# Differential attention: the two scaled maps of a head added on GpSimd before turning and the value product

## Chip, cores and metric

The kernel runs on one core of one Trainium2 chip. The metric is the device time of one execution in microseconds (us). Each figure for it is a median over runs; the profile is that of a separate, single execution.

## What is computed

A first block of two layers works on 512 tokens of width 1024. Each layer is half a feed-forward, a token mixer of three kinds of attention, and another half feed-forward. A second block with retention and gated linear attention follows. The change concerns the mixer's attention alone, and in it the differential heads. Cut to what matters:

```python
def diff_attention(q, k, v, lam):
    ...
        s = jnp.einsum('bqhmd,bkhmd->bhmqk', qb, k).astype(jnp.float32) * scale
        s = jnp.where(kpos[None, :] <= qpos[:, None], s, NEG)
        p = jax.nn.softmax(s, axis=-1)
        a = p[:, :, 0] - lam * p[:, :, 1]
        return jnp.einsum('bhqk,bkhd->bqhd', a.astype(v.dtype), v)
```

There are four differential heads (`DIFF_H`), each with two maps m = 0 and 1 of 32-wide queries and keys and one 64-wide value. Beside them the mixer has four latent-attention heads ("mla", one map each) and eight sparse-attention heads ("nsa"), each with a selected ("slc") and a window ("win") map; a compressed map ("cmp") of all eight is handled by itself.

## The kernel before

Everything is written out by engine, with semaphores; each engine has its own `attention(layer)` function. The attention of a layer goes over four query tiles of 128 rows in the order `TILE_AT = (3, 0, 2, 1)`. Tile i sees (i + 1) x 128 keys, so n = 512, 128, 384 and 256 in this order. Within a tile there are `UN` = 14 steps, one for each unit of `UNIT_MAPS`. A unit is a pair of maps: two units of latent attention (steps 0 and 1), four of differential attention (steps 2 to 5), eight of sparse attention (steps 6 to 13). Before the change a differential unit holds the same map m of two heads, h and h + 1. All 56 units of a layer are numbered t or u through the tiles.

What happens to unit u, in the order of its way:

- In step u, TensorE makes the scores of both maps into two of four PSUM banks (L3365) and adds the causal mask with an identity product (L3367). It waits there for the exponentials of unit u - 2, which used the same banks.
- VectorE takes both row maxima (L2409). ScalarE takes the exponentials into `probs`, a ring of three units, and their sums (L1458). Ahead of that it waits until unit u - 3, which holds the same ring place, has been turned.
- In step u + 1, VectorE takes the reciprocals of the sums (L2423), and GpSimd multiplies each map by its reciprocal and by a factor: 1 for latent maps and for m = 0 (L962), the negative lambda in `lam_stats` for m = 1 (L960), a gate for sparse maps (L958). GpSimd does this in place and gives `probs_ready` once a unit.
- In step u + 3 (`X_LAG`), TensorE turns each map, 128 keys at a time, into bank 4 (first map, slot 0) and bank 5 (second map, slot 1) (L3396). ScalarE copies slot 0 to `probs_t` (L1448), VectorE slot 1 (L2418). `probs_t` is double buffered.
- In step u + 4 (`O_LAG`), TensorE multiplies the turned maps by the values (L3437) and gives `o_done`. For a differential head the products of m = 0 and m = 1 accumulate in the same PSUM place, so the difference of the maps is formed there.

An f32 product is recorded as two matmuls, a turn as one. In a tile of n keys, a differential unit therefore has 2 n / 128 turn records and 4 n / 128 value-product records.

Work of other kinds lies between the steps on the same queues. The compressed map is made in steps 1 to 6: its softmax is on VectorE and ScalarE, GpSimd scales it behind the unit of step 3 (L968), TensorE turns it in step 6 into bank 4 (L3403), and VectorE copies it out (L2390). `TURN_ORDER` lists who uses bank 4 in which order: a turn into it waits (`first_turn_read`) until the turn listed before it has been read. In the `ADA_STEPS` of each tile TensorE also makes products for the second block (L3460). Their weights come by SyncE's queue into `ada_raw`, a ring of three loads of 512 KB of which one such step takes two; a load is issued when TensorE has read its place (L860). VectorE copies the result to `diff_rows`, TensorE turns it in the step after (L3383), and VectorE adds it to `mod` (L2428). In step 10 the differential outputs of the tile are squared, in step 11 summed over the head for their norm.

## Time and profile before

| what | before |
|---|---|
| median of 3 runs | 3585.42 us (3579.69 to 3586.85) |
| profiled execution, its span | 3577.6 us |
| profiled execution, time around the span | not given by the page |
| TensorE busy | 3496.6 us, 98% |
| VectorE, ScalarE, GpSimd busy | 1683.2, 1484.3, 1522.5 us |
| mean granted TensorE clock | 0.993 |

The profiled execution is one by itself. Its span goes from its first to its last instruction, and the page gives no other time of it; the runs' times stand beside it. PE is TensorE's matmul stream, DVE is VectorE, ACT is ScalarE, POOL is GpSimd, SP is SyncE. Busy time counts instructions that run and not those that wait. Matmuls are pipelined: the record of one lasts into the next, so that their durations add up to more than the time they take.

### The profile page before, as it was taken

The page shows a single profiled execution, that of the slowest core. Times are in us where ns is not written, and L with a number is a line of the kernel's source. Part 1 is how long each engine was busy: PE and PEld are TensorE (multiplying, and loading weights), DVE is VectorE, ACT ScalarE, POOL GpSimd, SP SyncE. Part 2 cuts the span into 40 slices and gives each one's busy share as a digit, 9 for nine tenths or more (in the row PEclk, how much of TensorE's full clock was granted, in tenths as well). Part 3 has the DMA queues.
Part 4 walks back from the last instruction along what each step waited for, and adds up shares of the span by engine and source line. Part 5 has one row for each costly group of instructions (what it writes and reads, how often), then busy time and mean ns, then how long its engine had stood idle before and what let it go on. Part 6 is the DMA issues. An engine that isn't in the chain of part 4 may idle for free.

```text
span 3577.6 us, 56728 instructions
## 1 busy us (share of the span) xinstructions
PE 3496.6 (98%) x21603; PEld 2932.5 (82%) x21603; DVE 1683.2 (47%) x2814; ACT 1484.3 (41%) x2466; POOL 1522.5 (43%) x1352
## 2 busy tenths in 40 slices
PE   8999999999999999999999999999999999999998
PEld 7999776688998999776689997888888786778887
DVE  8456635575657565644575656211112504661112
ACT  5344434554545454534554545312112325443223
POOL 4555543445455554543435554323233532034443
PEclk9999999999999999999999999999999999999999
DMA  4343443323333343433314333222212323013332
GB/s 124 105 113 89 113 121 107 101 60 106 106 92 97 106 111 90 98 117 121 117 49 118 86 103 100 65 65 59 65 58 60 90 64 88 30 55 98 100 94 65
DMA packets 569573, 322.63 MB, mean 90 GB/s; under 512 B 30282, under 2 KB 563376, under 8 KB 569008
## 3 DMA queue, kind: packets, MB, share of 16 engines
q1 hardware_dynamic: 569392, 320.22, 31.4%
q8 instruction: 113, 1.85, 0.2%
q14 instruction: 68, 0.56, 0.1%
HBM read 318.08 MB, written 2.10 MB: 89 GB/s over the span
## 4 chain that ended last, share of the span: by engine, by line
PE 65%; issue 21%; POOL 8%; DVE 3%; ACT 1%; POOLq 0%; ACTq 0%; DVEq 0%
PE psum L3052 21%; PE psum L2945 16%; PE psum L3159 12%; POOL w_lo L945 7%; PE psum L3365 2%; PE psum L3437 2%; PE psum L3396 2%; PE psum L3339 1%; PE psum L3086 1%; PE psum L3089 1%; PE psum L3460 1%; PE psum L3206 1%; PE psum L3476 1%; PE psum L3367 1%; POOL set_lo L996 0%
## 5 line engine op out<-in xcount | busy, mean ns | idle before, releaser
L945 POOL TENSOR_TENSOR w_lo<-w_raw,w_hi 128x512 fp32r<-128x512 f32 x488 | 656.0, 1367 | 1107.9 <-ACT w_hi L1033 1107.9
L1033 ACT ACTIVATE w_hi<-w_raw 128x1024 fp32r<-128x1024 f32 x244 | 257.6, 1058 | 842.3 <-PE psum L2945 714.6
L2945 PE MATMUL psum<-h_hi,w_hi 128*128 128x512 f32 x1136 | 454.5, 400 | 1.4 <-POOL w_lo L945 1.4
L2945 PE MATMUL psum<-h_hi,w_lo 128*128 128x512 f32 x1136 | 447.2, 394 | 0.0
L2945 PE MATMUL psum<-h_lo,w_hi 128*128 128x512 f32 x1136 | 444.3, 391 | 0.0
L996 POOL TENSOR_TENSOR set_lo<-w_raw,set_hi 128x512 fp32r<-128x512 f32 x224 | 292.6, 1334 | 225.3 <-ACT set_hi L1112 222.3
L3052 PE MATMUL psum<-t_hi,set_hi 128*128 128x256 f32 x1280 | 363.4, 284 | 10.1 <-ACT gated L1102 8.2
L3052 PE MATMUL psum<-t_lo,set_hi 128*128 128x256 f32 x1280 | 362.4, 283 | 0.0
L3052 PE MATMUL psum<-t_hi,set_lo 128*128 128x256 f32 x1280 | 362.3, 283 | 0.0
L3159 PE MATMUL psum<-a_hi,set_hi 128*128 128x512 f32 x704 | 277.0, 393 | 2.8 <-DVE a_lo L2096 2.8
L3052 PE MATMUL psum<-b_hi,set_hi 128*128 128x256 f32 x960 | 272.6, 284 | 1.8 <-DVE gated L2168 1.8
L3159 PE MATMUL psum<-a_lo,set_hi 128*128 128x512 f32 x704 | 274.1, 389 | 0.0
L3159 PE MATMUL psum<-a_hi,set_lo 128*128 128x512 f32 x704 | 274.0, 389 | 0.0
L3052 PE MATMUL psum<-b_lo,set_hi 128*128 128x256 f32 x960 | 272.2, 284 | 0.0
L3052 PE MATMUL psum<-b_hi,set_lo 128*128 128x256 f32 x960 | 272.2, 284 | 0.0
L2945 PEld LDWEIGHTS psum<-h_hi,w_hi 128*128 128x128 f32 x1136 | 213.3, 188 | 60.5 <-issue 10.9
L978 POOL TENSOR_TENSOR set_lo<-w_raw,set_hi 128x512 fp32r<-128x512 f32 x160 | 212.6, 1349 | 114.9 <-ACT set_hi L1089 108.0
L2062 DVE TENSOR_TENSOR gated<-silu_g,psum 128x512 f32<-128x512 f32 x66 | 37.6, 597 | 474.8 <-ACT silu_g L1157 474.8
L984 POOL TENSOR_TENSOR set_lo<-w_raw,set_hi 128x512 fp32r<-128x512 f32 x160 | 210.9, 1339 | 114.8 <-ACT set_hi L1092 114.8
L3052 PEld LDWEIGHTS psum<-t_hi,set_hi 128*128 128x128 f32 x1280 | 245.8, 192 | 12.0 <-POOL set_lo L978 8.1
L2945 PEld LDWEIGHTS psum<-h_lo,w_hi 128*128 128x128 f32 x1136 | 213.3, 188 | 50.3 <-issue 4.3
L2945 PEld LDWEIGHTS psum<-h_hi,w_lo 128*128 128x128 f32 x1136 | 213.3, 188 | 45.9
(626 smaller groups left out, 8085.8 us busy)
## 6 DMA issues: line engine op xcount, KB each, us to landing
w_raw<-ffn_w SPq DMA_DIRECT2D x120, 512.0 KB, 3.8
w_raw<-ffn_w_gate SPq DMA_DIRECT2D x88, 512.0 KB, 4.0
w_raw<-ffn_w_up SPq DMA_DIRECT2D x88, 512.0 KB, 3.9
ada_raw<-ada_w SPq DMA_DIRECT2D x72, 512.0 KB, 4.7
w_raw<-ffn_w_down SPq DMA_DIRECT2D x64, 512.0 KB, 4.1
w_raw<-w_in SPq DMA_DIRECT2D x60, 512.0 KB, 3.8
w_raw<-ffn_w_down SPq DMA_DIRECT2D x32, 384.0 KB, 3.6
w_raw<-w_out SPq DMA_DIRECT2D x24, 512.0 KB, 4.1
```

What stands on the lines that cost most here:

```text
L945: last = nc.gpsimd.tensor_tensor(w_lo[:, i, at], w_raw[:, i, at], w_hi[:, i, at].bitcast(F32), ALU.subtract)
L978: last = nc.gpsimd.tensor_tensor(lo[:, at], w_raw[:, 2 * r, at], hi[:, at].bitcast(F32), ALU.subtract)
L984: last = nc.gpsimd.tensor_tensor(lo[:, to], w_raw[:, 2 * r + 1, at], hi[:, to].bitcast(F32), ALU.subtract)
L996: last = nc.gpsimd.tensor_tensor(set_lo[i // 2][:, to], w_raw[:, i, at], set_hi[i // 2][:, to].bitcast(F32), ALU.subtract)
L1033: nc.scalar.activation(w_hi[:, pos, :], w_raw[:, pos, :], ACT.Copy).then_inc(hi_ready, 1)
L2062: last = nc.vector.tensor_tensor(gated[:, i, o:o + n], silu_g[:, i, o:o + n], up, ALU.mult)
L2945: last = nc.tensor.matmul(dst, w[:, pos, k * P:(k + 1) * P], rhs[g][r](k0 + k), start=k == 0 and m == 0, stop=k == nk - 1 and m == 2)
L3052: last = nc.tensor.matmul(dst, w[r][:, at], x[:, k, cols], start=not onto and k == 0 and m == 0, stop=k == HALF_K - 1 and m == 2, skip_gro ...
L3159: last = nc.tensor.matmul(psum[:, 6 + i % 2, :], w[i // 2][:, at], x[:, k, :], start=k == m == 0, stop=k == nf - 1 and m == 2)
L3365: nc.tensor.matmul(banks[m][:, 0:n], q(slice(tile * P, (tile + 1) * P)), k(n), start=True, stop=False)
L3396: last = nc.tensor.transpose(psum[:, 4 + m, b * P:(b + 1) * P], probs[:, u % 3, m, b * P:(b + 1) * P], ident[:])
L3437: last = nc.tensor.matmul(o_place(kind, h), v(b), probs_t[u % 2][:, x, b * P:(b + 1) * P], start=first and b == 0, stop=final and b == TIL ...
```

## The change

Each differential unit now holds one head: its maps m = 0 and m = 1. GpSimd scales m = 1 first and then m = 0, each with its own increment of `probs_ready`, waits until both are counted, and adds the second map to the first in place, with a third increment. TensorE turns only the sum: the sum of an even head (0, 2) into slot 0, that of an odd head (1, 3) into slot 1. Two differential units thus make one event. Turning, copies and value products are counted by events (`event_of`, `EN` = 12 a tile, `NE` = 48 a layer) instead of units. ScalarE copies in the units with slot 0, VectorE in those with slot 1, and the value products run once an event, behind the unit that has slot 1. `TURN_ORDER` lists only units that use slot 0. The scores, exponentials and scalings are the same in number and size; which keys stand together in a unit differs.

The diff, cut to its core (the remaining lines replace `u`, `UN` and `NU` by `e`, `EN` and `NE` where events are counted):

```diff
 UNIT_MAPS = ([[("mla", h, 0), ("mla", h + 1, 0)] for h in (0, 2)]
-             + [[("diff", h, m), ("diff", h + 1, m)] for h in (0, 2) for m in range(2)]
+             + [[("diff", h, m) for m in range(2)] for h in range(DIFF_H)]
...
+UNIT_SLOTS = [(0, 1) if maps[0][0] != "diff" else (maps[0][1] % 2,) for maps in UNIT_MAPS]
+EVENT_OF = [sum(1 in slots for slots in UNIT_SLOTS[:s]) for s in range(UN)]
+EN = EVENT_OF[-1] + 1
+NE = EN * TT
...
-    if _t >= X_LAG:
-        TURN_ORDER.append(("unit", _t - X_LAG))
+    if _t >= X_LAG and 0 in unit_slots(_t - X_LAG):
+        TURN_ORDER.append(("unit", event_of(_t - X_LAG)))
...
+        def unit_scaled(layer, u):
+
+            diff_maps = sum(UNIT_MAPS[x % UN][0][0] == "diff" for x in range(u + 1))
+            return probs_ready(layer, u + 1 + 2 * diff_maps)
+
+        def maps_scaled(layer, u):
+
+            diff_maps = sum(UNIT_MAPS[x % UN][0][0] == "diff" for x in range(u))
+            return probs_ready(layer, u + 2 * diff_maps + 2)
...
-                    for m, (kind, h, second) in enumerate(UNIT_MAPS[u % UN]):
+                    for m, (kind, h, second) in reversed(list(enumerate(UNIT_MAPS[u % UN]))):
...
                         elif second:
-                            last = nc.gpsimd.tensor_scalar(rows, rows, inv, lam_stats[:, 4:5], ALU.mult, ALU.mult)
+                            nc.gpsimd.tensor_scalar(rows, rows, inv, lam_stats[:, 4:5], ALU.mult, ALU.mult).then_inc(probs_ready.sem, 1)
+                        elif kind == "diff":
+                            nc.gpsimd.tensor_scalar(rows, rows, inv, ones[:, 0:1], ALU.mult, ALU.mult).then_inc(probs_ready.sem, 1)
+                            pool.wait_ge(*maps_scaled(layer, u))
+                            last = nc.gpsimd.tensor_tensor(rows, rows, probs[:, u % 3, 1, 0:n], ALU.add)
...
-                        act.wait_ge(*probs_turned(layer, 2 * u + 1))
-                        if u >= 2:
-
-                            act.wait_ge(*o_done(layer, u - 1))
-                        n = (TILE_AT[u // UN] + 1) * P
-                        nc.scalar.activation(probs_t[u % 2][:, 0, 0:n], psum[:, 4, 0:n], ACT.Copy).then_inc(probs_t_act.sem, 1)
+                        e, slots = event_of(u), unit_slots(u)
+
+                        act.wait_ge(*probs_turned(layer, 2 * e + slots[0] + 1))
+                        if 0 in slots:
+                            if e >= 2:
+
+                                act.wait_ge(*o_done(layer, e - 1))
+                            n = (TILE_AT[u // UN] + 1) * P
+                            nc.scalar.activation(probs_t[e % 2][:, 0, 0:n], psum[:, 4, 0:n], ACT.Copy).then_inc(probs_t_act.sem, 1)
...
-                    if 0 <= u < NU:
-                        dve.wait_ge(*probs_turned(layer, 2 * u + 2))
-                        if u >= 2:
-
-                            dve.wait_ge(*o_done(layer, u - 1))
+                    if 0 <= u < NU and 1 in unit_slots(u):
+                        e = event_of(u)
+                        dve.wait_ge(*probs_turned(layer, 2 * e + 2))
+                        if e >= 2:
+
+                            dve.wait_ge(*o_done(layer, e - 1))
...
-                        pe.wait_ge(*probs_ready(layer, u + 1))
-                        x = TURN_AT["unit", u]
-                        for m in range(2):
-                            if x and m == 0:
+                        pe.wait_ge(*unit_scaled(layer, u))
+                        e, slots = event_of(u), unit_slots(u)
+                        x = TURN_AT["unit", e]
+                        for m, slot in enumerate(slots):
+                            if x and slot == 0:
 
                                 pe.wait_ge(*first_turn_read(layer, x - 1))
-                            if u and m == 1:
-                                pe.wait_ge(*probs_t_dve(layer, u))
+                            if e and slot == 1:
+                                pe.wait_ge(*probs_t_dve(layer, e))
                             for b in range(TILE_AT[u // UN] + 1):
-                                last = nc.tensor.transpose(psum[:, 4 + m, b * P:(b + 1) * P], probs[:, u % 3, m, b * P:(b + 1) * P], ident[:])
+                                last = nc.tensor.transpose(psum[:, 4 + slot, b * P:(b + 1) * P], probs[:, u % 3, m, b * P:(b + 1) * P], ident[:])
...
-                    if 0 <= u < NU:
+                    if 0 <= u < NU and 1 in unit_slots(u):
                         j, at = divmod(u, UN)
-                        pe.wait_ge(*probs_t_act(layer, u + 1))
-                        pe.wait_ge(*probs_t_dve(layer, u + 1))
+                        e = event_of(u)
+                        heads = UNIT_MAPS[at] if 0 in unit_slots(u) else [("diff", UNIT_MAPS[at][0][1] - 1, 0), UNIT_MAPS[at][0]]
+                        pe.wait_ge(*probs_t_act(layer, e + 1))
+                        pe.wait_ge(*probs_t_dve(layer, e + 1))
```

## Rows read from the trace of the kernel before

**Rows 1.** The page's head: span, and busy time by engine.

```profile
span 3577.6 us, 56728 instructions
...
PE 3496.6 (98%) x21603; PEld 2932.5 (82%) x21603; DVE 1683.2 (47%) x2814; ACT 1484.3 (41%) x2466; POOL 1522.5 (43%) x1352
```

**Rows 2.** Stretch, attention: us; PE, PEld, DVE, ACT, POOL busy; PEclk; DMA; GB/s.

```profile
540.64:722.44 181.80, 172.62 (x1657) 111.78 (x1657) 98.30 (x251) 92.69 (x301) 71.92 (x118) 0.95 0.32 101
```

**Rows 3.** Waits, first and second layer's attention: us in total, times, longest.

```profile
PE psum L3403 <- ACT probs_t L1448: 1.3, 4, 0.3
...
PE psum L3403 <- ACT probs_t L1448: 1.5, 4, 0.5
```

**Rows 4.** TensorE's timeline, 512 keys: start, us, engine, line, operation.

```profile
576.49 1.04 PE L3396 MATMUL psum<-ident,probs 128*128 128x128 f32 x8
577.46 1.09 PE L3437 MATMUL psum<-probs_t,v_diff 128*64 128x128 f32 x16
578.48 1.07 PE L3460 MATMUL psum<-ada_raw,cond 128*32 128x256 f32 x16
```

**Rows 5.** The same timeline for 384, 256 and 128 keys.

```profile
655.80 0.82 PE L3396 MATMUL psum<-ident,probs 128*128 128x128 f32 x6
656.55 0.88 PE L3437 MATMUL psum<-probs_t,v_diff 128*64 128x128 f32 x12
657.36 1.07 PE L3460 MATMUL psum<-ada_raw,cond 128*32 128x256 f32 x16
...
700.80 0.61 PE L3396 MATMUL psum<-ident,probs 128*128 128x128 f32 x4
701.33 0.66 PE L3437 MATMUL psum<-probs_t,v_diff 128*64 128x128 f32 x8
701.92 1.07 PE L3460 MATMUL psum<-ada_raw,cond 128*32 128x256 f32 x16
...
622.00 0.39 PE L3396 MATMUL psum<-ident,probs 128*128 128x128 f32 x2
622.32 0.44 PE L3437 MATMUL psum<-probs_t,v_diff 128*64 128x128 f32 x4
622.69 0.49 PE L3365 MATMUL psum<-k_win,q_nsa 64*128 64x128 f32 x4
```

**Rows 6.** Stretches of steps 5 to 9: 128 keys, 512, 128, 256; columns of rows 2.

```profile
612.86:624.92 12.06, 11.82 (x100) 6.45 (x98) 5.17 (x19) 5.69 (x26) 5.16 (x12) 0.72 0.43 142
1649.17:1669.17 20.00, 19.66 (x200) 12.80 (x197) 11.52 (x22) 9.31 (x24) 6.69 (x11) 1.00 0.47 149
1698.92:1708.51 9.59, 9.14 (x100) 5.38 (x98) 5.07 (x19) 5.57 (x26) 5.16 (x12) 1.00 0.53 175
...
1777.66:1791.72 14.06, 13.71 (x151) 8.39 (x149) 7.70 (x21) 7.08 (x26) 6.05 (x12) 1.00 0.44 141
```

**Rows 7.** Groups by line and form on GpSimd: busy us, mean ns, idle before.

```profile
L945 POOL TENSOR_TENSOR w_lo<-w_raw,w_hi 128x512 fp32r<-128x512 f32 x488 | 656.0, 1367 | 1107.9 <-ACT w_hi L1033 1107.9
```

**Rows 8.** Timeline of all engines, step 6 of 512 and of 128 keys.

```profile
569.87 0.15 DVE L2423 RECIPROCAL scaled_inv<-exp_sum 128x2 f32<-128x2 f32 x1
569.94 0.40 DVE L2390 COPY cmp_pt<-psum 128x256 f32<-128x256 f32 x1
...
570.12 1.52 POOL L960 TENSOR_SCALAR probs<-probs,scaled_inv,lam_stats 128x512 f32<-128x512 f32 x2 [1.91 <-DVE scaled_inv L2423]
...
1698.44 0.88 POOL L960 TENSOR_SCALAR probs<-probs,scaled_inv,lam_stats 128x128 f32<-128x128 f32 x2 [2.15 <-DVE scaled_inv L2423]
1699.28 0.60 POOL L968 TENSOR_TENSOR cmp_p<-cmp_p,cmp_stats 128x248 f32<-128x248 f32 x1
...
1700.70 0.39 PE L3396 MATMUL psum<-ident,probs 128*128 128x128 f32 x2
```

**Rows 9.** TensorE's timeline, 256 keys: the next products with ada_raw.

```profile
707.13 1.07 PE L3460 MATMUL psum<-ada_raw,cond 128*32 128x256 f32 x16
```

**Rows 10.** DMA issues from 701.9 to 702.7: KB each, median us to landing.

```profile
ada_raw<-ada_w SPq DMA_DIRECT2D x1, 512.0 KB, 3.5
```

More of the change, by code:

```diff
@@ L93, with event_of, unit_slots @@
 FIRST_NSA = 2 + DIFF_H
+UNIT_SLOTS = [(0, 1) if maps[0][0] != "diff" else (maps[0][1] % 2,) for maps in UNIT_MAPS]
+EVENT_OF = [sum(1 in slots for slots in UNIT_SLOTS[:s]) for s in range(UN)]
+EN = EVENT_OF[-1] + 1
+NE = EN * TT
+FIRST_NSA_EVENT = EVENT_OF[FIRST_NSA]
+def event_of(u):
+    return u // UN * EN + EVENT_OF[u % UN]
+def unit_slots(u):
+    return UNIT_SLOTS[u % UN]
 TILE_AT = (3, 0, 2, 1)
@@ L531, in build @@
         exp_ready = signal("exp_ready", NU)
-        probs_turned = signal("probs_turned", 2 * NU)
-        probs_t_act = signal("probs_t_act", NU)
-        probs_t_dve = signal("probs_t_dve", NU)
-        o_done = signal("o_done", NU)
+        probs_turned = signal("probs_turned", 2 * NE)
+        probs_t_act = signal("probs_t_act", NE)
+        probs_t_dve = signal("probs_t_dve", NE)
+        o_done = signal("o_done", NE)
         factor_ready = signal("factor_ready", NU)
-        probs_ready = signal("probs_ready", NU)
+        probs_ready = signal("probs_ready", NU + 2 * DIFF_H * TT)
         ada_read = signal("ada_read", ADA_SLOTS)
@@ L1433, in last_high @@
                 def last_high(i):
-                    act.wait_ge(*o_done(layer, (i + 1) * UN))
+                    act.wait_ge(*o_done(layer, (i + 1) * EN))
                     nc.scalar.activation(h_hi[:, 4:8, TILE_AT[i] * P:(TILE_AT[i] + 1) * P], psum[:, 7, :].rearrange("p (c q) -> p c q", c=4),
@@ L1454, in attention @@
                         for m in range(2):
-                            if m and u >= 0:
-                                act.wait_ge(*probs_turned(layer, 2 * u + 2))
+                            if m and u >= 0 and slots == (0, 1):
+                                act.wait_ge(*probs_turned(layer, 2 * e + 2))
                             last = nc.scalar.activation(probs[:, t % 3, m, 0:n], psum[:, score_banks(t) + m, 0:n], ACT.Exp,
@@ L1467, in attention @@
                         if step == AT_FIRST:
-                            act.wait_ge(*o_done(layer, i * UN + FIRST_NSA))
+                            act.wait_ge(*o_done(layer, i * EN + FIRST_NSA_EVENT))
                             if i:
@@ L1479, in attention @@
                 act.wait_ge(*diff_moved(layer, TT))
-                act.wait_ge(*probs_turned(layer, 2 * NU - 2))
+                act.wait_ge(*probs_turned(layer, 2 * NE - 2))
                 for outer in range(2):
@@ L2387, in cmp_turn @@
                 if i:
-                    dve.wait_ge(*o_done(layer, (i - 1) * UN + FIRST_NSA + 7))
+                    dve.wait_ge(*o_done(layer, (i - 1) * EN + FIRST_NSA_EVENT + 7))
                 nc.vector.tensor_copy(cmp_pt[:], psum[:, 4, 0:2 * P].rearrange("p (g q) -> p g q", g=2)).then_inc(cmp_pt_ready.sem, 1)
@@ L2411, in attention @@
                     u = t - X_LAG
-                    if 0 <= u < NU:
-                        dve.wait_ge(*probs_turned(layer, 2 * u + 2))
-                        if u >= 2:
-                            dve.wait_ge(*o_done(layer, u - 1))
+                    if 0 <= u < NU and 1 in unit_slots(u):
[3 more added lines that the diff above has]
+                            dve.wait_ge(*o_done(layer, e - 1))
                         n = (TILE_AT[u // UN] + 1) * P
-                        nc.vector.tensor_copy(probs_t[u % 2][:, 1, 0:n], psum[:, 5, 0:n]).then_inc(probs_t_dve.sem, 1)
+                        nc.vector.tensor_copy(probs_t[e % 2][:, 1, 0:n], psum[:, 5, 0:n]).then_inc(probs_t_dve.sem, 1)
                     u = t - 1
@@ L3431, in attention @@
                         for b in range(TILE_AT[j] + 1):
-                            for x, head in enumerate(UNIT_MAPS[at]):
-                                kind, h, m = head
+                            for x, head in enumerate(heads):
+                                kind, h, _ = head
                                 _, _, v = key_values(*head)
-                                first = kind == "mla" or kind == "diff" and m == 0
-                                final = kind in ("mla", "win") or kind == "diff" and m == 1
-                                last = nc.tensor.matmul(o_place(kind, h), v(b), probs_t[u % 2][:, x, b * P:(b + 1) * P],
+                                first = kind in ("mla", "diff")
+                                final = kind in ("mla", "diff", "win")
+                                last = nc.tensor.matmul(o_place(kind, h), v(b), probs_t[e % 2][:, x, b * P:(b + 1) * P],
                                                         start=first and b == 0, stop=final and b == TILE_AT[j])
```

## The prediction

> **What bounds the kernel now.** I read the page's busy times first [rows 1]: TensorE is busy in 3496.6 of 3577.6 us, so a microsecond taken out of its stream counts in full wherever nothing else ends last. Then the table by stretches: the first layer's attention takes 181.8 us, with TensorE busy for 172.6 at 0.95 of its clock, while VectorE, ScalarE and GpSimd work 98, 93 and 72 us [rows 2]. TensorE paces this stage too; the rest of its time, 9.2 us, is short waits, of which one kind matters here: the turning of the compressed probabilities (L3403) waits in each tile for ScalarE's copy of the map turned just ahead of it, 1.3 us in one layer and 1.5 in the other, four times each [rows 3]. Last comes the timeline of TensorE for the price of what goes. A record overlaps the next one, so a duration there is too long; the price of a group is the distance from its start to the next group's start.
>
> **What goes from TensorE.** A query tile sees n = 512, 384, 256 or 128 keys and has four differential units. Each turns two maps now and one afterwards; two of the four units lose their value products, because the sums of two heads share one event.
> Turning. For 512 keys eight turns run from 576.49 to the value products at 577.46, so 0.97 us [rows 4]. For 384, 256 and 128 keys six, four and two turns take 0.75, 0.53 and 0.32 [rows 5]. That is 0.108 us a turn and 0.10 a group ((0.97 - 0.32) / 6 = 0.108), and the group stays. Leaving out four, three, two and one turns saves 0.43, 0.32, 0.22 and 0.11, in all 1.08 us; times four units and two layers 8.6 us.
> Value products. The whole group goes in two units of a tile: 577.46 to 578.48 is 1.02 us for 512 keys [rows 4], then 0.81, 0.59 and 0.37 [rows 5], in all 2.79; times two units and two layers 11.2 us.
> The wait of L3403. Afterwards the unit turned just ahead of it has only slot 1, which VectorE reads out. The slot-0 bank was last read a step earlier, so the 1.3 + 1.5 = 2.8 us go [rows 3], unless GpSimd takes ScalarE's place; see below.
> The eviction copies of probs_t halve for these units (8 of 56 fewer in a layer on ScalarE, and 8 of 56 on VectorE). I cost that at nothing: both engines are at most 58% busy in these stretches [rows 6], and TensorE's work covers them.
>
> **What is added, on GpSimd.** Each differential unit still has its two scalings, in the other order, then a wait for its own semaphore, then one addition of n columns. No addition of this form is in the trace. The nearest row by form is the two-input operation of 512 columns, 1.367 us (2.67 ns a column) [rows 7]; a smaller one has 248 columns and 0.60 us [rows 8]. In proportion to columns I take 1.37, 1.03 and 0.68 us, and for 128 columns between 0.34 and the 0.60 of the larger tile, say 0.5. No row shows GpSimd waiting for itself. The nearest is its wait for VectorE: the reciprocal ends at 569.87 + 0.15 = 570.02 and the scaling starts at 570.12 [rows 8], so 0.1 us, which I take; the bounds are nothing (back to back, 1699.28 against 1699.32, they even overlap [rows 8]) and three times as much. Per layer that is 4 x (1.37 + 1.03 + 0.68 + 0.5 + 4 x 0.1) = 16 us of GpSimd time, none of it on TensorE's path as long as each sum is ready when its turn comes.
> That cover I checked unit by unit from both timelines. With 512 keys GpSimd starts the last unit at 570.12 and needs 1.52; its turn starts at 576.49 [rows 8, 4], a slack of 4.85 us. The addition and wait take 1.47 of it and TensorE's advance in steps 5 to 7 (three halved turns, one group of value products, one wait) 2.65, while the unit itself is issued earlier by part of that; some 0.7 us is left. The stretch as a whole has 20.0 us; it shrinks by 4 x 0.43 + 2 x 1.02 + 0.34 = 4.1 to 15.9, in which GpSimd has 6.7 + 4 x 1.47 = 12.6 [rows 6]: 79%, no bound. The narrowest place is the tile of 128 keys. There the second unit ends at 1698.44 + 0.88 = 1699.32 and is turned at 1700.70; the scaling of the compressed maps behind it ends at 1699.88 and would be wanted at about 1700.8 [rows 8]. With 0.44 to 0.70 more the two are ready at 1699.8 to 1700.0 (wanted at 1700.59) and 1700.3 to 1700.6 (wanted at 1700.8): just in time.
> Queues. Nothing is moved on SyncE's queue, but its ada_raw loads are issued after products on TensorE, three buffers deep, and the products now come sooner. The closest pair is in the tile of 256 keys, steps 7 and 9: 5.2 us apart now (701.92 to 707.13 [rows 5, 9]), 5.2 - 2 x 0.22 - 0.59 = 4.2 later. The load issued about 0.7 us behind the start of the products at 701.92 [rows 5] lands after 3.5 us [rows 10], at 706.1; its half of the next products, now due at 707.6, would start at about 706.6. It stays covered, with little to spare. Behind the new wait on GpSimd stand the scaling of the next unit and, once a tile, of the compressed maps; TensorE waits for both, at the places just checked.
> What is late next: in the two steps without value products VectorE's copies and ScalarE's exponentials follow sooner upon each other. I take 1 us in all for waits there, above all in the tile of 128 keys: an estimate, between nothing and the 4 us that the whole products of that kind in two layers' 128- and 256-key tiles come to (2 x 2 x (0.59 + 0.37) = 3.8 [rows 5]).
>
> **The sum.** 8.6 + 11.2 + 2.8 - 1.0 = 21.6 us. The profiled execution has a span of 3577.6 us [rows 1], hence 3556.0. The page gives no time around that span; the median of the runs, 3585.4, is 7.8 longer, so I predict 3585.4 - 21.6, about 3564 us.
>
> **A rule against the change.** The pair of 512-column scalings at 570.12 starts inside a copy of VectorE's out of PSUM, which runs from 569.94 to 570.34, and lasts its usual 1.52 us [rows 8]; nothing there looks like a block. The Trainium skill, in SBUF — State Buffer, section Who interferes with whom, says that VectorE and GpSimd share one pair of ports as an exclusive lock, and that a copy on VectorE can take it when it runs in a two-port mode. By that an addition that meets such a copy would wait for it whole. In rows that would be, for a copy of 512 columns, twice the 0.40 us of that one of 256 on top of the 1.47 above, about the 0.7 us left at 512 keys, so the sum would stay 21.6 within a microsecond; I count a chance that it is worse into the second rival.
>
> **Rivals.** (1) *The place of the removed products stays empty.* VectorE's chain of maximum, copy and reciprocal, not TensorE, ends the two shortened steps; then the 11.2 us come back as waits and 8.6 + 2.8 = 11.4 are left: 3574. For it: in the 128-key stretch ScalarE is already busy for 5.57 of 9.59 us [rows 6], and each of its steps follows VectorE's. Against: VectorE and ScalarE are busy for 7.7 and 7.1 of 14.1 us even in the tile of 256 keys [rows 6]. 12%.
> (2) *GpSimd becomes the bound: slower.* Place: the four units in steps 3 to 6 of each tile. If each sum comes a whole addition late, TensorE waits 4 x (1.37 + 1.03 + 0.68 + 0.5) = 14.3 us a layer, 28.6 in all, against 21.6 won: 3585.4 + 7.0 = 3592. It decides once the delay per unit passes the slack, that is when wait and addition take more than 2.2 us at 512 keys, one and a half times what I take, or more than about 1.2 us at 128. Against: the row of 1.367 us and 79%. 6%.
> (3) *The clock falls.* The 128-key stretch exists twice with the same 100 matmul records: 9.59 us at clock 1.00 in one layer, 12.06 at 0.72 in the other, part of it at the lower level of 1.2 GHz [rows 6]. So one such fall costs 2.5 us; why only one layer has it no row tells, and after the change these stretches hold fewer matmuls. The Trainium skill (TensorE: Matmul & The Clock Gate, section HAM oscillation — how this bites in real kernels) says that waits between bursts of matmuls can bring the clock down again, which the 0.72 bears out. One new fall in each of three or four stretches gives 3571 to 3574; the loss of the old one gives 3561. 13% for the falls.
> (4) *It does nothing*, because the time returns behind the stage. After attention TensorE goes on with products whose weights are loaded, so 2%: 3585.
>
> **How the numbers follow.** The forecast has the remaining 67%. Its own range is 3557 to 3571: at the upper end 2.8 us of the L3403 wait stay and 4 us of new waits appear, at the lower end the old clock fall goes, the 1 us of new waits does not come, and the runs scatter by 3 or 4 us. With rivals 1 and 3, 3557 to 3577 leaves out the slower case, no effect and the tails. About 0.2%, 7 us, is what can be told from no change here. Faster means below 3578: the forecast and nearly all of rivals 1 and 3, 86%. Same gets the fourth rival and tails, 8%. Slower is rival 2, 6%.
>
> **What would show it.** Right: turns on L3396's groups fall from 560 to 480 records, value products on L3437 from 1120 to 960; L3403 no longer waits for ScalarE; the 512-key stretch takes 15.5 to 16.5 us; 32 new GpSimd additions of at most 1.4 us, each ended before its turn starts; the two attention stages are 10 to 11 us shorter each, and what follows keeps its lengths. Wrong: matmuls of L3396 waiting for GpSimd's probs (rival 2); L3365 or the value products waiting for ScalarE or VectorE in steps 6 and 8 (rival 1); a granted clock below 0.9 in a stretch that had 1.00 (rival 3); additions near 3 us; or stages after attention that grow by what it lost.

## The result, and the profile after

| | before | after |
|---|---|---|
| median of four runs each, side by side | 3584.15 us (3579.69 to 3586.85) | 3555.24 us (3551.35 to 3560.34) |
| ratio, 95% interval | | 0.9922 (0.9908 to 0.9935) |
| profiled execution: time, span | time not on record, 3577.6 us | 3551.76, 3549.8 us |
| mean granted TensorE clock of that execution | 0.993 | 0.994 |

The change makes the kernel faster by 28.9 us, 0.8%. 3564 was predicted, between 3557 and 3577, so the measured median lies 1.8 us below the range. The forecast was right in sign and in mechanism, and its 21.6 us too small: by a quarter against the 28.9, and by some 12% against the 24 to 25 us that the change is worth at equal clock (below).

The head of the page of the kernel after, beside [rows 1]:

```profile
span 3549.8 us, 56216 instructions
...
PE 3474.0 (98%) x21363; PEld 2914.5 (82%) x21363; DVE 1674.1 (47%) x2798; ACT 1478.0 (42%) x2450; POOL 1552.3 (44%) x1384
```

TensorE has 240 records fewer (80 turns, 160 of value products), GpSimd 32 instructions and 29.8 us more. Next the table by stretches, columns as in [rows 2]. Of the kernel before, the second layer's attention and in it steps 5 to 9 of 384 keys, which the rows ahead of the prediction lack:

```profile
1627.60:1806.01 178.41, 169.03 (x1656) 109.99 (x1656) 98.18 (x251) 92.58 (x301) 71.92 (x118) 0.98 0.33 102
1731.16:1748.46 17.30, 16.96 (x181) 10.58 (x179) 9.74 (x21) 8.53 (x26) 6.94 (x12) 1.00 0.39 123
```

Of the kernel after, the first layer's attention, and in it steps 5 to 9 of 512, 128, 384 and 256 keys; then the second layer's attention, and steps 5 to 9 of its tile of 128 keys:

```profile
541.98:710.02 168.04, 160.13 (x1536) 102.15 (x1536) 94.06 (x243) 89.31 (x293) 86.05 (x134) 0.97 0.35 109
563.53:579.20 15.67, 15.67 (x152) 9.36 (x148) 9.94 (x20) 8.12 (x22) 10.19 (x13) 1.00 0.61 188
608.95:618.19 9.24, 9.24 (x88) 5.33 (x86) 4.60 (x17) 4.96 (x24) 6.48 (x15) 0.82 0.56 186
640.83:654.87 14.04, 14.04 (x144) 8.06 (x143) 8.53 (x19) 7.66 (x24) 9.97 (x15) 1.00 0.48 151
684.08:695.73 11.65, 11.65 (x126) 6.75 (x124) 6.90 (x19) 6.41 (x24) 8.25 (x15) 1.00 0.54 173
1616.37:1781.44 165.07, 157.17 (x1536) 100.45 (x1537) 94.10 (x243) 89.33 (x293) 86.03 (x134) 0.99 0.36 111
...
1681.75:1689.59 7.84, 7.84 (x88) 4.79 (x87) 4.64 (x17) 4.96 (x24) 6.46 (x15) 1.00 0.68 219
```

The two attention stages are shorter by 13.8 and 13.3 us, where 10 to 11 were expected. In steps 5 to 9 TensorE now shows as busy without a gap, though the modelled ends of its records can hide one (see the account of the prediction). At the full clock these stretches took 20.00, 9.59, 17.30 and 14.06 us before (the 384-key one just shown, the others in [rows 6]) and take 15.67, 7.84, 14.04 and 11.66 after: 4.33 + 1.75 + 3.26 + 2.40 = 11.7 us a layer, 23.5 in all. Steps 0 to 4 and 10 to 13 of every tile but the first five steps of the stage keep their lengths to 0.02 us. So 23.5 of the 27.1 us of both stages are accounted for. Of the other 3.6, the 128-key tile of the first layer gives 1.1 (12.06 to 9.24 us, at clocks of 0.72 and 0.82, is 2.8 instead of 1.75), and the first five steps give 2.5 (22.48 and 21.57 us before, 21.55 and 19.96 after). Those five steps hold nothing that the change took out.

The timelines of TensorE and of GpSimd around the last two differential units of 512 keys:

```profile
567.90 0.61 PE L3430 MATMUL psum<-ident,probs 128*128 128x128 f32 x4
568.35 0.38 PE L3437 MATMUL psum<-ident,cmp_p 128*128 128x128 f32 x2
568.66 1.07 PE L3496 MATMUL psum<-ada_raw,cond 128*32 128x256 f32 x16
...
574.03 0.60 PE L3430 MATMUL psum<-ident,probs 128*128 128x128 f32 x4
574.57 1.07 PE L3496 MATMUL psum<-ada_raw,cond 128*32 128x256 f32 x16
```

```profile
567.92 1.28 POOL L990 TENSOR_TENSOR probs<-probs 128x512 f32<-128x512 f32 x1
...
570.85 0.77 POOL L988 TENSOR_SCALAR probs<-probs,scaled_inv,ones 128x512 f32<-128x512 f32 x1
571.71 1.27 POOL L990 TENSOR_TENSOR probs<-probs 128x512 f32<-128x512 f32 x1
```

A unit is turned in four records, and what comes behind it is no value product (574.57). The compressed map follows the turn at once (568.35; the line was L3403, its wait stood in [rows 3]). The last sum ends at 571.71 + 1.27 = 572.98, and its turn starts at 574.03: 1.05 us to spare. GpSimd's wait for itself costs 571.71 - (570.85 + 0.77) = 0.09 us. TensorE's waits in the first layer's attention after (us in total, times, longest):

```profile
PE psum L3416 <- DVE diff_rows L2483: 2.5, 2, 2.0
PE psum L3466 <- DVE probs_t L2451: 2.4, 3, 0.9
PE psum L3473 <- DVE mod L2461: 2.2, 3, 0.9
PE psum L3398 <- ACT v_win L1324: 0.8, 1, 0.8
PE psum L3496 <- DMA ada_raw<-ada_w: 0.6, 1, 0.6
```

The wait for ScalarE's copy is gone, none for GpSimd has come, and the other kinds are those of before. So the open question was not whether the mechanism holds but where the surplus over 21.6 us came from: from the change (theory B in what follows) or from the clock of single executions (theory A).

### The profile page after: what moved, and what is told of

The parts are those of the page before. It is cut to its first block, busy times and chain, and to the rows that moved or that the text cites. A ratio compares the mean times of both kernels' runs of the same rounds, so it can differ in the third digit from the quotient of the medians.

```text
span 3549.8 us, 56216 instructions
## 1 busy us (share of the span) xinstructions
PE 3474.0 (98%) x21363; PEld 2914.5 (82%) x21363; DVE 1674.1 (47%) x2798; ACT 1478.0 (42%) x2450; POOL 1552.3 (44%) x1384
## 4 chain that ended last, share of the span: by engine, by line
PE 65%; issue 21%; POOL 8%; DVE 3%; ACT 1%; POOLq 0%; ACTq 0%; DVEq 0%
PE psum L3085 21%; PE psum L2978 16%; PE psum L3192 12%; POOL w_lo L971 7%; PE psum L3398 2%; PE psum L3473 2%; PE psum L3430 2%; PE psum L3372 1%; PE psum L3119 1%; PE psum L3122 1%; PE psum L3496 1%; PE psum L3239 1%; PE psum L3512 1%; PE psum L3400 1%; POOL set_lo L1026 0%
```

## The experiments

Each is the kernel after with one edit, or the kernel before with one. "Before" in a ratio is the kernel before on the same chip.

**The kernel after again.** No edit; a second profile.

> The changed kernel unaltered, for its spread. Theory A (TensorE's stream): the undisturbed stretches of steps 5 to 9 again take 15.67, 7.84, 14.04 and 11.66 us within 0.05, and the gain over the kernel before is 23.5 us from them; what goes beyond that (the first five steps and the tile of 128 keys in the first layer) moves by 1 to 4 us from execution to execution, because it is the granted clock. Theory B (the surplus belongs to the change): the first five steps of both layers again take 21.55 and 19.96 us within 0.3, and the 128-key stretch of the first layer again 9.24.

Measured: 3556.51 us (3552.11 to 3561.05, five runs), ratio 0.9918 (0.9905 to 0.9931). The stretches of 512 and 256 keys are 15.67 and 11.66 us again. The profiled execution, the slowest of the five, has lower clocks elsewhere; its stretches of 128 and 384 keys in the first layer and of 384 in the second:

```profile
605.77:615.13 9.36, 9.36 (x89) 5.43 (x87) 4.70 (x17) 4.96 (x24) 6.47 (x15) 0.82 0.56 182
638.04:654.91 16.87, 16.87 (x144) 9.36 (x143) 8.44 (x19) 7.41 (x23) 9.65 (x15) 0.82 0.40 126
1714.58:1730.84 16.26, 16.25 (x145) 9.14 (x143) 8.02 (x19) 7.41 (x23) 9.31 (x14) 0.85 0.42 131
```

The same 144 matmul records took 14.04 us at clock 1.00 in the first profile and 16.87 at 0.82 here. The first five steps of the stage: before, first layer; after, both layers; then this second profile, first layer:

```profile
540.64:563.12 22.48, 19.92 (x127) 11.33 (x127) 11.11 (x23) 9.38 (x24) 9.02 (x11) 0.77 0.40 125
541.98:563.53 21.55, 18.98 (x126) 10.41 (x127) 11.10 (x23) 9.41 (x24) 10.18 (x12) 0.84 0.43 132
1616.37:1636.33 19.96, 17.40 (x127) 9.25 (x127) 11.10 (x23) 9.40 (x24) 9.38 (x11) 0.91 0.47 142
538.77:560.35 21.58, 19.02 (x127) 10.61 (x127) 11.10 (x23) 9.40 (x24) 9.81 (x11) 0.84 0.42 131
```

Nearly the same records take 22.5, 21.55 or 20.0 us at clocks of 0.77, 0.84 and 0.91. In the second profile both layers took 21.58, so the 19.96 did not come again, as theory B wanted it to; the fall in the 128-key tile of the first layer did (9.36). So the gain of steps 5 to 9 at the full clock is fixed, and the clock around it varies from execution to execution: theory A.

**The kernel before again**, for the same question on its side.

> The kernel before, unaltered, for a second profile of it. If the rest of the gain beyond the stretches lies in the clock of single executions, this one has 20.00, 9.59, 17.30 and 14.06 us again in steps 5 to 9 wherever the granted clock is full, and falls of 1.5 to 3 us in other places or another number than in the first profile; its time then goes with its mean clock, about 2.5 us for each 0.001. If the kernel before has its falls at fixed places, this profile looks like the first one, with one fall, in the 128-key tile of the first layer.

Measured: 3579.61 us (3577.97 to 3587.38, eight runs). Its profiled execution (3587.31 us) has these stretches: 128 keys in the first layer, 512 and 128 in the second:

```profile
611.54:626.57 15.03, 14.79 (x100) 8.02 (x98) 5.34 (x19) 5.63 (x26) 5.34 (x12) 0.55 0.33 110
1654.63:1674.63 20.00, 19.66 (x200) 12.80 (x196) 11.52 (x22) 9.31 (x24) 6.24 (x10) 1.00 0.48 148
1704.38:1716.46 12.08, 11.84 (x100) 6.46 (x98) 5.16 (x19) 5.69 (x26) 5.16 (x12) 0.72 0.43 143
```

20.00 us stands; the 128-key tile, 9.59 at the full clock, took 15.03 and 12.08, and the first five steps 21.58 and 22.45. With that, all runs whose clock is listed can be laid side by side (59 of the kernel before, nine of the kernel after), as means at the same mean granted clock (clocks that only one of the kernels has are left out):

| granted clock | before | after | difference |
|---|---|---|---|
| 0.990 | 3585.7 (15 runs) | 3561.1 (1) | 24.6 |
| 0.991 | 3583.6 (7) | 3559.5 (2) | 24.1 |
| 0.992 | 3580.7 (15) | 3556.7 (3) | 24.0 |
| 0.994 | 3576.6 (4) | 3551.7 (3) | 24.9 |

Time goes with the clock by about 2.4 us for each 0.001, in both kernels. At equal clock the change is worth 24 to 25 us, with one to three runs of the kernel after in a row; what that has beyond the 23.5 of the stretches, about 1 us, stays open. The means over all, 3582.2 and 3556.2, differ by 26.0; the other 1.6 us go with a mean clock of 0.9922 against 0.9915. Single runs scatter by about 0.0015 in clock, so nine of them do not show that the change raised it. The last 2.9 of 28.9 are the draw of the first comparison: its four runs of before are 2.0 us above that kernel's mean, its four of after 0.9 below.

**The new grouping alone.** The kernel before, with this and nothing else:

```diff
-             + [[("diff", h, m), ("diff", h + 1, m)] for h in (0, 2) for m in range(2)]
+             + [[("diff", h, m) for m in range(2)] for h in range(DIFF_H)]
```

> The kernel before with one line changed: a differential unit holds one head's two maps, both still turned and both multiplied by the values, accumulating as before. Theory A: no change, ratio 1.000 within 0.002, and steps 5 to 9 take 20.0, 9.6, 17.3 and 14.06 us as before. Theory B: the arrangement by itself gives some 2 to 6 us, seen in the first steps of the attention. A rival on TensorE: products of both maps now go to the same PSUM place one behind the other, which could cost or save some 0.01 to 0.05 us each, 160 of them.

Measured: 3602.2 us (3595.54 to 3608.31, six runs), ratio 1.0051 (1.0036 to 1.0065), which neither theory had. The 512-key value products of step 8, and what follows them:

```profile
1676.74 1.96 PE L3437 MATMUL psum<-probs_t,v_diff 128*64 128x128 f32 x16
1678.63 1.07 PE L3460 MATMUL psum<-ada_raw,cond 128*32 128x256 f32 x16
```

1678.63 - 1676.74 = 1.89 us, against 1.02 for as many records before [rows 4]. The four groups of a tile cost 0.87, 0.65, 0.44 and 0.22 us more each at 512, 384, 256 and 128 keys. All 16 products of such a group go to one head's output place; before, and in the change's shared event, two heads take turns, in different halves of the output rows.

**Head by head.** The kernel after, with the two heads of a shared event one behind the other:

```diff
-                        for b in range(TILE_AT[j] + 1):
-                            for x, head in enumerate(heads):
+                        for b, x in ([(b, x) for x in range(2) for b in range(TILE_AT[j] + 1)] if heads[0][0] == "diff" else
+                                     [(b, x) for b in range(TILE_AT[j] + 1) for x in range(2)]):
+                            for head in heads[x:x + 1]:
```

> As after the change, but within a differential group of value products all blocks of the even head come first and then those of the odd head; the same products, the same places, the same results, only the order inside the group differs. If what made the regrouping alone slow is that neighbouring products go to the same 64 output rows and cannot overlap, each such group gets longer by what it got there, 0.87, 0.65, 0.44 and 0.22 us at 512, 384, 256 and 128 keys: two groups a tile, two layers, 8.7 us, about 3565, and the 512-key stretch is 17.4 us. If it was which maps share a unit (the order of the scores or of the copies): no change, 3556 and 15.67.

Measured: 3561.84 us (3557.76 to 3564.37, four runs), ratio 0.9951 (0.9936 to 0.9967). The group of 512 keys, eight records to one half and then eight to the other:

```profile
575.18 1.58 PE L3474 MATMUL psum<-probs_t,v_diff 128*64 128x128 f32 x16
576.69 1.13 PE L3398 MATMUL psum<-k_slc,q_nsa 64*128 64x512 f32 x4
```

It takes 1.51 us: 0.49 more than in turns, not 0.87. At 384 keys (six and six) it is 0.27 more, at 256 (four and four) and 128 (two and two) nothing. So the order inside the group does matter, and both expectations are off. The lengths look as if only the part of a run beyond some four records were paid, so that products of different places could overlap a few records apart; that is a reading of three lengths and not shown. That it is the same half, and not the same place, which keeps products apart was not separated: two heads of one half would have to accumulate in one bank at once.

**Turns twice, and value products twice.** The kernel after, with each differential sum turned twice (the first), or each differential group of value products made twice, to the same result (the second).

```diff
-                            for b in range(TILE_AT[u // UN] + 1):
+                            for b in 2 * list(range(TILE_AT[u // UN] + 1)) if len(slots) == 1 else range(TILE_AT[u // UN] + 1):
...
-                        for b in range(TILE_AT[j] + 1):
+                        for b in 2 * list(range(TILE_AT[j] + 1)) if heads is not UNIT_MAPS[at] else range(TILE_AT[j] + 1):
```

> The changed kernel with each turn of a sum done twice into the same place. Theory A: the 80 turns come back in full at 0.108 us, 8.6 us slower than the changed kernel (4.3 a layer; 1.7 in the 512-key stretch, so 17.4 there). Rival (the shortened steps are ended by VectorE or ScalarE, so that turns lie partly in waits): less than 5 us.

> The changed kernel with each differential value product group done twice, the second starting anew. Theory A: 11.2 us slower than the changed kernel (1.02, 0.81, 0.59 and 0.37 us a group, eight groups a layer; the 512-key stretch takes 17.7). Rival (the places of the removed products were filled with waits): less than 6 us.

Measured: 3571.28 us (3570.35 to 3571.59, four runs), ratio 0.9961 (0.9946 to 0.9975); and 3568.19 us (3564.59 to 3570.42, four runs), 0.9953 (0.9938 to 0.9968). Stretches of 512 and of 384 keys, turns twice; then values twice:

```profile
563.88:581.30 17.42, 17.42 (x168) 11.11 (x165) 10.06 (x20) 8.12 (x22) 10.03 (x13) 1.00 0.54 169
642.20:660.32 18.12, 18.12 (x157) 10.83 (x155) 8.60 (x19) 7.43 (x23) 9.63 (x15) 0.83 0.36 118
```

```profile
562.03:579.45 17.42, 17.42 (x184) 11.10 (x180) 9.95 (x20) 8.70 (x23) 11.14 (x14) 1.00 0.58 182
640.80:658.60 17.80, 17.79 (x168) 10.52 (x166) 8.03 (x19) 7.40 (x23) 9.86 (x14) 0.85 0.38 119
```

Step by step, where the clock is full, the turns give 1.75 + 1.22 + 0.87 + 0.37 = 4.2 us a layer, 8.4 in all, about what the prediction had (8.6); step 5 of 384 keys, where the clock fell, is counted like step 6. A repeated value group gives 0.87, 0.65, 0.44 and 0.22, in all 8.7, less than the 11.2 expected; a whole one has a change-over of some 0.15 besides (1.02 - 0.87), eight a layer, which makes 11.1. The profiles of before and after bear that out: step 8 of 512 keys, which lost four turns and a group, went from 4.18 to 2.72 us, and 1.46 is 0.44 for the turns (the shrinkage of step 5) and 1.02 for the group. In both kernels the 384-key tile had a lower clock in both layers, which is most of what they cost beyond that.

**The addition left out, one more, two more.** The kernel after, with the sum left out; with one further addition behind it; with two, each behind a wait for the one ahead of it.

```diff
-                            nc.gpsimd.tensor_scalar(rows, rows, inv, ones[:, 0:1], ALU.mult, ALU.mult).then_inc(probs_ready.sem, 1)
-                            pool.wait_ge(*maps_scaled(layer, u))
-                            last = nc.gpsimd.tensor_tensor(rows, rows, probs[:, u % 3, 1, 0:n], ALU.add)
+                            last = nc.gpsimd.tensor_scalar(rows, rows, inv, ones[:, 0:1], ALU.mult, ALU.mult)
```

```diff
                             last = nc.gpsimd.tensor_tensor(rows, rows, probs[:, u % 3, 1, 0:n], ALU.add)
+                            for _ in range(1):
+                                last = nc.gpsimd.tensor_tensor(probs[:, u % 3, 1, 0:n], probs[:, u % 3, 1, 0:n], probs[:, u % 3, 1, 0:n], ALU.add)
```

```diff
-                            last = nc.gpsimd.tensor_tensor(rows, rows, probs[:, u % 3, 1, 0:n], ALU.add)
+                            nc.gpsimd.tensor_tensor(rows, rows, probs[:, u % 3, 1, 0:n], ALU.add).then_inc(probs_ready.sem, 1)
+                            for k in range(2):
+                                pool.wait_ge(*maps_scaled(layer, u, 1 + k))
+                                last = nc.gpsimd.tensor_tensor(probs[:, u % 3, 1, 0:n], probs[:, u % 3, 1, 0:n], probs[:, u % 3, 1, 0:n], ALU.add)
+                                if k == 0:
+                                    last.then_inc(probs_ready.sem, 1)
```

> Leaves out the addition and GpSimd's wait for itself: only map 0 is turned, so the second map is missing from the result; all else as after the change. If the additions are hidden (the prediction's cost of nothing for 1.27, 1.00, 0.73 and 0.455 us a unit), TensorE's stretches of steps 5 to 9 keep 15.67, 7.84, 14.04 and 11.66 us and the whole stays at about 3556, but for the scatter of the clock (3 or 4 us). If the additions hold TensorE up somewhere (the second rival in part), the stretches get shorter, above all that of 128 keys, and the whole falls by more than 4 us.

> One more addition of the same form behind each sum, into the place of map 1, which nobody reads afterwards; the result is the same. A unit then takes GpSimd 4.1 us at 512 keys, against 3.1 us that TensorE takes for a step. From the profile after the change, unit by unit: the last sum of 512 keys ends at about 574.5 instead of 572.98 and is turned at 574.03, so 0.5 us late; at 384 keys the third is some 0.9 late, at 256 the third 0.4, at 128 the compressed map 0.5 to 1. That is 2 to 3 us a layer, 4 to 6 in all: about 3561. The prediction's own point (wait and addition above 2.2 us at 512 keys) puts this kernel, with 2.6, just beyond it. If GpSimd has more room than the profile shows: no change.

> Two more additions behind each sum, each with a wait for the one ahead of it; the result is the same. A unit takes GpSimd about 5.5, 4.6, 3.5 and 2.5 us at 512, 384, 256 and 128 keys. Four units and the compressed map's scaling then end about 6.1, 5.7, 3.0 and 2 to 3 us behind the place at which the last one is turned now: some 17 us a layer, 34 in all, so about 3590, slower than before the change; waits of the turns for GpSimd's probs of 10 us a layer and more. This is the second rival brought about on purpose. If GpSimd's time is hidden whatever it is: 3556.

Measured: 3555.96 us (3554.33 to 3562.12, four runs), ratio 0.9928 (0.9903 to 0.9953), without the addition; 3557.23 (3553.68 to 3561.76, four runs), 0.9932 (0.9908 to 0.9956), with one more; 3583.61 (3578.66 to 3586.83, seven runs; an eighth took 8737.57 us, unexplained, and is left out), 1.0003 (0.9991 to 1.0015), with two more. The 512-key stretch of the kernel without the addition, of that with one more and of that with two more, each followed by TensorE's wait for GpSimd in the first layer's attention, where there is one:

```profile
562.64:578.31 15.67, 15.67 (x152) 9.36 (x149) 9.94 (x20) 8.12 (x22) 6.24 (x10) 1.00 0.61 189
```

```profile
560.24:576.30 16.06, 15.89 (x153) 9.40 (x149) 10.00 (x20) 8.12 (x22) 13.62 (x17) 1.00 0.59 185
```

```profile
PE psum L3432 <- POOL probs L992: 0.6, 2, 0.4
```

```profile
560.11:582.19 22.08, 17.96 (x152) 9.88 (x148) 10.14 (x20) 8.11 (x22) 17.58 (x21) 0.92 0.45 143
```

```profile
PE psum L3435 <- POOL probs L993: 6.7, 5, 2.1
```

The addition costs nothing: without it GpSimd works 6.24 instead of 10.19 us here, and TensorE's stretch stays at 15.67. One more costs 1.9 us over both layers' steps 5 to 9, less than half of the 4 to 6 expected, and too little for a median to tell. Two more bring the second rival about: 27 us (34 expected), part of it a lower clock (0.92 here), and the whole gain is gone. At 512 keys the point of decision lies where the prediction put it, 2.2 us, between 1.36 us of wait and addition (hidden) and 2.6 (0.4 and 0.1 us lost in the two layers). At 128 keys it lies lower than the 1.2 us predicted: 1.0 us, of which the second addition is 0.455, already lengthens the stretch from 7.84 to 8.07.

**The wait put back.** The kernel after, with L3437 waiting for the copy of the map turned just ahead.

```diff
                             pe.wait_ge(*first_turn_read(layer, TURN_AT["cmp", i] - 1))
+                            pe.wait_ge(*probs_t_dve(layer, event_of(u) + 1))
```

> As after the change, but the turning of the compressed map waits for VectorE's copy of the map turned just ahead of it, where before the change it waited for ScalarE's. If the wait that went was worth what the waits' list said, 0.35 us each, eight times: 2.8 us, and the 512-key stretch is 16.0 us instead of 15.67. If VectorE, whose copy stands behind a maximum over two maps, is later than ScalarE was: up to 1 us each at 512 keys, some 6 in all. If the wait cost nothing because another wait ends last: 0.

Measured: 3562.15 us (3560.98 to 3565.49, four runs), ratio 0.994 (0.9917 to 0.9963). The wait of the first layer:

```profile
PE psum L3438 <- DVE probs_t L2451: 3.7, 4, 1.6
```

The stretches of 512, 384, 256 and 128 keys grow by 1.76, 0.83, 0.61 and 0.88 us where the clock is full, 8.2 in all. That is nearly three times the 2.8 us of the wait for ScalarE in [rows 3]: at 512 keys VectorE's copy stands behind a maximum of 1.23 us. So a wait at this place is paid in full, and its price depends on who stands in front. What the wait for ScalarE was worth, this run does not show; the rows below do.

**Two further versions.** What is left of waits in the list above was tried: products with ada_raw a step sooner in three tiles, and then in that of 128 keys alone.

```diff
-ADA_STEPS = [UN * i + at for i, steps in enumerate(((0, 2, 4, 6, 8, 13), (3, 6, 9), (3, 5, 7, 9, 13), (3, 5, 7, 9))) for at in steps]
+ADA_STEPS = [UN * i + at for i, steps in enumerate(((0, 2, 4, 6, 8, 13), (2, 5, 8), (2, 5, 7, 9, 13), (2, 5, 7, 9))) for at in steps]
```

> As after the change, but the products with ada_raw that stand in step 3 of the tiles of 128, 384 and 256 keys are made in step 2, and in the tile of 128 keys those of steps 6 and 9 in steps 5 and 8; the results are the same. The latent units' first value products then no longer wait for the addition to mod (2.2 us a layer), nor the compressed product of the 128-key tile for the copy behind it (0.7 us). If these waits are paid in full: 2 to 3 us a layer, 4 to 6 in all, about 3551. If the loads of ada_raw, now closer to the last pair in front, or the reading of the compressed scores end last instead: 3556 or some us more.

> As after the change, with one of the moves of the run before this alone: in the tile of 128 keys the products with ada_raw of step 3 are made in step 2; the results are the same. Steps 0 to 4 of that tile took 14.33 instead of 15.01 us in the run with all moves; if that is this move's own, and steps 5 to 9 keep 7.84 us (or about 9.2 where the clock falls), 0.7 us a layer are won, 1.4 in all: less than a median of five runs can tell, so the stretches have to show it. If the loads come later for it, steps 5 to 9 get longer by as much, and nothing is won.

Measured: 3561.13 us (3556.46 to 3566.22, five runs), ratio 0.9952 (0.9938 to 0.9967); and 3552.87 (3549.21 to 3556.02, five runs), 0.9921 (0.9907 to 0.9934), no different from the change's own 0.9918. In the first, the tile of 128 keys won 0.68 and 0.40 us at its ends and lost 1.7 in steps 5 to 9, and the first five steps of 384 keys took 1.2 longer. In the second, TensorE in the 128-key tile:

```profile
607.41 0.33 PE L3430 MATMUL psum<-ident,probs 128*128 128x128 f32 x1
607.98 0.44 PE L3437 MATMUL psum<-ident,cmp_p 128*128 128x128 f32 x2 [0.23 <-POOL cmp_p L998]
```

Steps 0 to 4 won 0.68 us and steps 5 to 9 lost 0.61 (8.45 against 7.84). The compressed map now waits for GpSimd, at the place that the prediction called just in time. Neither version beats the change.

## Why the prediction was right and wrong

*TensorE's stream paces the stage, and what leaves it counts in full: right.* Turns 8.4 us by the run that made them twice, 8.8 by step 5 of each tile, which lost nothing else (8.6 predicted); value products 11.1 (11.2).

*The L3403 wait goes: right, and more than its row.* Step 6 of 512 keys lost four turns, a group of value products and this wait, and went from 4.93 to 2.94 us: 1.99 - 0.43 - 1.02 = 0.54 are the wait's. The tiles of 384, 256 and 128 keys give 0.54, 0.53 and 0.64 in the same way (128 in the second layer, at the full clock): 4.5 us in two layers, where 2.8 was taken from the waits' list. TensorE before, 512 keys, second layer:

```profile
1653.98 1.04 PE L3396 MATMUL psum<-ident,probs 128*128 128x128 f32 x8
1655.37 0.41 PE L3403 MATMUL psum<-ident,cmp_p 128*128 128x128 f32 x2 [0.34 <-ACT probs_t L1448]
```

The list counts from the end of the last record, 1653.98 + 1.04 = 1655.02. By the distance from start to start, the measure that the prediction used for its other terms, the step from turns to L3403 is 1.39 us; eight turns at 0.108 are 0.87 of it, and 0.52 go. L3403's own distance fell from 0.34 to 0.31 besides.

*GpSimd's addition is hidden: right.* 1.27, 1.00, 0.73 and 0.455 us (1.37, 1.03, 0.68 and 0.5 estimated), 0.09 for the wait (0.1), 1.05 us to spare at 512 keys (0.7), and nothing won without it. The eight of 512 columns last at most 1.28 us; the one from 563.20 does too, though a copy of VectorE's out of PSUM (563.67 to 564.09) falls inside it. The block that the Trainium skill describes (SBUF — State Buffer, Who interferes with whom) showed in no row here.

*"I take 1 us in all for waits there": about right in size.* The waits' list shows none, but step 7 of 384 and of 256 keys shrank by 0.14 and 0.03 us where half the turns, 0.32 and 0.22, had gone. After, first layer, 384 keys:

```profile
646.68 0.41 DVE L2422 COPY cmp_pt<-psum 128x256 f32<-128x256 f32 x1
646.95 0.28 PE L3400 MATMUL psum<-causal_b,ident_b 128*128 128x128 bf16 x2
647.24 0.52 PE L3430 MATMUL psum<-ident,probs 128*128 128x128 f32 x3
```

The turn may start when VectorE has copied the compressed map out of bank 4, at 646.68 + 0.41 = 647.09. It starts 0.29 us behind the mask's product, where this distance was 0.12 before (1739.27 to 1739.39). Without GpSimd's addition step 7 is as long, so it is not GpSimd that holds it up. Four such places cost 0.7 us: the prediction had the kind of wait, a copy of VectorE's, and not the tile, for which it named 128 keys.

*The sum, 21.6 us, is the step that failed, above all by one term.* The L3403 wait was sized at 2.8 us from the waits' list and came to 4.5. With 8.6 for the turns, 11.1 and 0.7 of new waits this makes the 23.5 of the stretches. That alone would have put the range 1.9 us lower, with the measured 3555.2 just at its end. At equal clock the change is worth 24 to 25 us; 1.6 more went with a slightly higher mean clock, for which the sum had no term, and 2.9 were the draw of four runs. How far outside the range the median fell is thus partly chance; the mean of all nine runs, 3556.2, still lies below it.

*"The runs scatter by 3 or 4 us": too little for the lower end.* The 59 runs of the kernel before lie between 3575.3 and 3592.3, and most of that goes with the clock. The median of three from which 21.6 was subtracted, 3585.4, is 3.2 above their mean. In every run on record the time is 1.9 to 2.0 us longer than the span, so the profiled execution of before took about 3579.6; most of the 7.8 us between its span and that median was not time around the span but a faster execution.

*Rival 3, the falls of the clock: real, but it did not decide.* In the two profiles of before the 128-key tile lost 2.5, 5.4 and 2.5 us in three of four layers, in those of after 1.4 and 1.5 in two of four. In return the 384-key tile, full before, lost 2.8 and 2.2 in the second profile of after. That is 10.4 against 8.0 us, and 1.0 more in steps 0 to 4 of 384 keys of that second profile. The first five steps, against their shortest of 19.96, lost 8.2 before and 4.8 after. Two profiles of each do not show that the change lessens the falls. Why a fall comes in one execution and not in the other is open: the same stretch with the same records had both. The Trainium skill (TensorE: Matmul & The Clock Gate, HAM oscillation — how this bites in real kernels) puts such falls down to waits between bursts; the 384-key fall does begin behind TensorE's two waits of that tile (0.57 and 0.87 us), but the execution at full clock has the same waits (0.56 and 0.87). Nor does the 0.72 of the 128-key tile bear the rule out by itself, as the prediction had it: ahead of it stands a wait of 0.60 us, and the layer at full clock has one of 0.61.

*Rivals 1, 2 and 4.* No empty place (step 8 shrank by its whole group), no bound on GpSimd with one addition (two cost 1.9 us, three 27), and what was won stayed won behind the stages: they are 27.1 us shorter, the whole span 27.8.

## What to carry to other kernels

Work that leaves the pacing engine's stream is worth the distance from its group's start to the next group's start, and it may be handed to an idle engine as long as that engine's last result comes before it is wanted, unit by unit; doubling the added work shows how near the edge is. Before a regrouping for another engine's sake, look at which neighbours then share an output place: here as many products cost 1.85 times as much. Price a wait by the same measure as the work around it, from start to start. And compare a change of under one per cent at equal granted clock, and set the range by how far that clock moves the time from run to run.

## What was not expected of the hardware

Sixteen value-product records of 64 output rows take 1.02 us when two halves take turns, 1.51 us as eight and eight, 1.89 us all to one place. The Trainium skill (TensorE: Matmul & The Clock Gate, Packing small matmuls — row/col tiling) says that several small matmuls can run at once in different tiles of the array, by output columns too. The trace agrees as far as the two halves go: in turns the records take little more than half the time that they take to one place. At 256 keys, four records and then four cost no more than turns.

The 128x512 f32 addition on GpSimd took 1.27 us and 128x128 0.455: 0.18 us and 2.1 ns a column, as a line through both.
